# Retention: scores two gate gemms ahead, and each head finished in the gate gemm behind its own

### Which function is being tuned?

```python
RET_HEADS, RET_QK_DIM, RET_V_DIM = 4, 256, 512
# u: (256, 1024) normed input; h: the residual; q, k, v and gate z: parts of u @ ret_w_in
q, k = rotary(q), rotary(k)
for each head:
    s = (q @ k.T) / 16 * decay            # 256 x 256, a decay for each direction of time
    o = s @ v                             # 256 x 512
    o = rmsnorm(o) * silu(z)              # over the head's 512 values; z is the head's gate
y = concat(heads) @ ret_w_out             # 2048 -> 1024
h = h + rmsnorm(y) * gain
```

### Which lines change?

The scores of heads 1, 2 and 3 move into g0 at (0,2), g0 at (1,2) and g1 at (0,2), on TensorE and on VectorE. The finish of heads 0, 1 and 2 moves to (1,2) of g1, g2 and g3, on VectorE and ScalarE, each with its copy of the sums and a load of the table for Ln and Exp. Only head 3 is finished in the output gemm, at (0,5), and its sums are taken at (0,4) there instead of (0,6).

```diff
+        SCORES_AT = {(0, 0, 2): 1, (0, 1, 2): 2, (1, 0, 2): 3}
 # TensorE
                     for j, k in gemm(f"{r}.g{hd}", R67, R67, 0, 2048):
                         if hd and (j, k) == (1, 0):
                             head_sums(hd - 1)
-                    if hd < 3:
-                        scores(hd + 1)
+                        if (hd, j, k) in SCORES_AT:
+                            scores(SCORES_AT[hd, j, k])
...
                 for j, k in gemm(r + ".o", R03, RB, 0, 4096):
-                    if (j, k) == (0, 6):
+                    if (j, k) == (0, 4):
                         head_sums(3)
 # VectorE
                     for j, k in walk(name):
-                        if hd == 3 and j == 0 and k in (1, 5):
-                            finish(k // 4)
+                        if (hd, j, k) in SCORES_AT:
+                            scores(SCORES_AT[hd, j, k])
+                        if hd and (j, k) == (1, 2):
+                            finish(hd - 1)
                         if k == 7:
                             scaled_to(name, j, GT, hd * 1024)
-                    if hd < 3:
-                        scores(hd + 1)
                     gated(r, hd, O[:, hd * 1024:(hd + 1) * 1024], GT[:, hd * 1024:(hd + 1) * 1024])
...
                 for j, k in to_post(r + ".o", n + 1):
-                    if j == 0 and k in (1, 6):
-                        finish(2 + k // 4)
+                    if (j, k) == (0, 5):
+                        finish(3)
 # ScalarE
                     for j, k in walk(name):
-                        if hd == 3 and j == 0 and k in (1, 5):
-                            if k == 1:
-                                logs()
-                            finish(k // 4)
-                        if hd and (j, k) == (0, 7):
+                        if hd and (j, k) == (1, 2):
                             sd(hd - 1)
+                            logs()
+                            finish(hd - 1)
...
                 for j, k in to_post(r + ".o", n + 1):
-                    if (j, k) == (0, 1):
-                        finish(2)
-                    if (j, k) == (0, 6):
+                    if (j, k) == (0, 5):
                         sd(3)
                         finish(3)
```

### What did one profiled run look like?

How to read it: one execution, slowest core, us unless ns; L and a number is a source line. 1 busy time by engine, 2 the same in 40 slices (tenths; PEclk the granted TensorE clock), 3 DMA queues, 4 the chain that set the end, 5 groups by cost and what they waited for, 6 DMA issues and landing times. The chain is left out here.

```text
span 2618.8 us, 49844 instructions
## 1 busy us (share of the span) xinstructions
PE 2572.3 (98%) x21518; PEld 2485.7 (95%) x21518; DVE 1763.3 (67%) x2231; ACT 1379.0 (53%) x1834; POOL 0.2 (0%) x4
## 2 busy tenths in 40 slices
PE   9999999999999999999999999999999999999998
PEld 9999999999998999999999999789989999999998
DVE  7668766656768756676756875477555885756774
ACT  5546645454468464545446544364465554446543
POOL 0000000000000000000000000000000000000000
PEclk9999999999999999999999999999999999999999
DMA  7554545555653344555544555645543555544554
GB/s 273 178 194 161 174 146 193 193 193 193 194 170 115 117 154 146 195 193 178 192 147 161 178 193 181 183 152 194 196 142 125 185 195 190 178 156 151 178 194 134
DMA packets 135162, 456.01 MB, mean 174 GB/s; under 512 B 20512, under 2 KB 26272, under 8 KB 134816
## 3 DMA queue, kind: packets, MB, share of 16 engines
q1 hardware_dynamic: 134800, 452.69, 53.2%
q10 hardware_dynamic: 144, 0.14, 0.0%
HBM read 450.15 MB, written 2.62 MB: 173 GB/s over the span
## 5 line engine op out<-in xcount | busy, mean ns | idle before, releaser
L280 PE MATMUL B<-R,WH 128*128 128x256 f32 x10432 | 2025.7, 279 | 15.4 <-DVE WL L1050 5.0
L280 PEld LDWEIGHTS B<-R,WH 128*128 128x128 f32 x10432 | 1656.9, 189 | 30.4 <-issue 10.8
L1045 DVE TENSOR_TENSOR WL<-SL,WH 128x1024 fp32r<-128x1024 f32 x835 | 1005.8, 1223 | 604.7 <-ACT WH L2132 603.2
L280 PE MATMUL B<-R,WL 128*128 128x256 f32 x4480 | 1241.5, 277 | 0.0
L2132 ACT ACTIVATE WH<-SL 128x1024 fp32r<-128x1024 f32 x835 | 861.9, 1053 | 465.1 <-PE B L280 439.3
L280 PEld LDWEIGHTS B<-R,WL 128*128 128x128 f32 x4480 | 845.8, 189 | 0.0
L280 PE MATMUL B<-RB,WH 128*128 128x256 f32 x1984 | 547.8, 276 | 0.3 <-DVE WL L1045 0.3
L280 PE MATMUL B<-RB,WL 128*128 128x256 f32 x1728 | 476.9, 276 | 0.0
L280 PEld LDWEIGHTS B<-RB,WH 128*128 128x128 f32 x1984 | 372.4, 188 | 0.6 <-DVE WL L1045 0.5
L280 PEld LDWEIGHTS B<-RB,WL 128*128 128x128 f32 x1728 | 324.3, 188 | 0.0
L280 PE MATMUL B<-WH,R 128*128 128x512 f32 x480 | 157.0, 398 | 0.0
(11 more groups left out here) (299 smaller groups left out, 1401.1 us busy)
## 6 DMA issues: line engine op xcount, KB each, us to landing
SL<-in_w SPq DMA_DIRECT2D x835, 512.0 KB, 3.4
CP<-in_cp SPq DMA_DIRECT2D x5, 768.0 KB, 6.5
BIG<-c_hp SPq DMA_DIRECT2D x12, 284.0 KB, 5.4
c_hp<-BIG SPq DMA_DIRECT2D x4, 288.0 KB, 4.6
PG<-c_hp SPq DMA_DIRECT2D x4, 284.0 KB, 5.3
PG<-in_mem SPq DMA_DIRECT2D x1, 1024.0 KB, 6.0
PK<-in_pk SPq DMA_DIRECT2D x1, 614.5 KB, 9.4
XG<-in_xT SPq DMA_DIRECT2D x1, 512.0 KB, 7.5
```

What stands on the lines that cost most here:

```text
L280: return p.matmul(o, left, right, start=first, stop=final, skip_group_check=True)
L1045: v.tensor_tensor(WL[t % NRAW][:, :], SL[t % NRAW][:, :], WH[t % NSPL][:, :].bitcast(F32), ALU.subtract).then_inc(s_lo, 1)
```

### What were the times without the change?

| what | value |
| --- | --- |
| median of 3 runs | 2619.69 us (2616.86 to 2624.18) |
| profiled execution | 2620.55 us, span 2618.8 us |
| TensorE matmul busy | 2572.3 us, 98% of the span |
| VectorE busy | 1763.3 us, 67% |
| ScalarE busy | 1379.0 us, 53% |
| granted TensorE clock | 0.995 of full speed |

### What was expected?

The prediction took the kernel to be bound by TensorE, busy for 98% of the span. Its terms, -4.7 + 1.2 + 1.0 = -2.5 us, gave 2617.2 us, with 2611 to 2623 as the range.

### Did it help?

The edit hardly moved the run time (+0.17%).

The changed kernel takes 2625.16 us in the median of 20 runs (2621.43 to 2627.68), the kernel before 2620.12 us in as many. The two medians lie 5.0 us apart; the ratio, 1.0017 with a 95% interval of 1.0011 to 1.0023, puts the loss at 4.5 us (2.9 to 6.0), where 2.5 us faster was forecast. The profiled execution took 2624.33 us, its span is 2622.5 us.

The account below looks back on a forecast made before the run.

Parts of the forecast that it names:

- the cuts: Three more places per layer where scores cut into the gemms: 0.2 us a time, 1.2 us for six.
- The gain: Output gemm, both retention layers: TensorE's two waits per layer for low halves were to go, 4.7 us less.
- The step that failed: Gate gemms after the first: a finish held late delays the next square and its sums by some 2 us.
- the room: Time before TensorE takes a head's sums in a gate gemm; a delay of some 2 us about uses it up.
- The term put at 1 us: Allowance for all delay that finishes in the gate gemms after the first bring to squares and sums: 1 us.
- The tail that was named: Later two gate gemms: finishes and table loads delay sums beyond the room, 12 us, ending at 2628 us; slower by over 0.3%: 0.07.

### Why was the prediction wrong?

**The cause.** A head's finish, put into the next gate gemm, lies on ScalarE's and VectorE's queues ahead of the square of the following head, whose additions TensorE's sums need. The two engines then need 17.65 us from head to head, TensorE 15.1 us, and TensorE waits 0.84 us for the sums of head 1 and 2.6 us for those of head 2 in each layer: 6.8 us of new waits for 4.7 us saved. With the table loads (and the Silu) taken out of the gate gemms and all else in place, the two engines' turn fell to 16.38 us, the waits to 2.2 us, and the kernel to 2617.89 us, beside 2619.37 us for the kernel before. That shows that the longer turn makes the waits. They are not the whole loss: in the profiled run new waits of 7.0 us (with 0.25 us for the sums of head 3) in place of 4.7, a fall of TensorE's clock behind one of them (1.64 us) and the cuts (0.29 us) make 4.2 us of the 4.34 us by which the two layers grew.

**The gain was right.** The prediction expected both waits for the low halves in each output gemm to go, 4.7 us. Not one of them is left.

**The cuts were mis-sized, by little.** The prediction charged 0.2 us for each of six new switches between kinds of matmul, 1.2 us. With the scores alone moved, the two layers took 0.29 us more, 0.05 us a switch; that kernel's time, 2620.76 us, differs from the one before by less than the measurement can tell. The slower pair behind a score is real, but what it loses is won ahead of it: eight fp32 matmuls by themselves hold TensorE for 1.54 us until the next one starts (1324.54 to 1326.08), while they add 1.73 us to a longer stretch (24 take 4.99 us in the kernel before, 16 take 3.26 us after).

**The step that failed** was that the finish "delays the next square and its sums by some 2 us, which about uses up the room", with 1 us allowed for it in all. It set one delay against one head's room, as if each head met it afresh. But the finish is part of a turn that starts where the last one ended: the lag is carried on, and the question was which of two turns is longer. The room was 3.0 us, and it was there once: the first turn of 18.67 us used it up, and the next, 17.65 us against TensorE's 15.1, was paid in full. The term put at 1 us measured 7.0 us of waits and, in the profiled run, 1.64 us of clock. The prediction named the multiplies, copies and subtractions of the finish, but added up no turn with its queues and handovers. ScalarE took the sums of head 1 only 3.6 us after TensorE had made them, because a Silu and a weight tile stood ahead in its queue and VectorE's two weight tiles stood ahead of that Silu; and ScalarE waited 1.6 us for VectorE's scale. The scores' move made it worse on the other side: with about 1.7 us of scores out of each of the later turns (16.56 us from sums to sums before, 14.83 us with the scores alone moved), TensorE came to the sums earlier. Where a head's scores were put back into one turn, that turn took 16.6 us and waited for nothing; the next, without scores, took 15.0 us and waited 2.50 us.

**The tail that was named came true in kind, not in size.** The prediction's strongest way to the other side was just this delay, at 3 us in four places, 12 us in all. It came to 0.84 and 2.6 us in each of the two layers. Its chance was put at 0.07 for a loss over 0.3%; the loss is 0.17%, inside the band of 0.3% but outside the range of 2611 to 2623 us.

**What nobody priced** is the clock. In the profiled run one of the two waits of 2.6 us was followed by 3.4 us at 0.52 of the clock, which cost 1.64 us; the other was not. The spread of the 20 runs fits: the eight whose mean granted clock is 0.995 or 0.996 took 2621.4 to 2623.1 us, in the median 1.9 us more than the kernel before; the ten at 0.993 took 2625.0 to 2627.7 us, 7.1 us more. The medians of all runs lie 5.0 us apart, so more than half of that goes with the clock. No run of the kernel before, of the 30 beside the experiments, was under 0.995. That the runs at 0.993 lost their clock at these waits is inferred from the one trace, not seen in each: falls come and go elsewhere too (from 845 to 850 us the profiled execution of the kernel before went at 0.66 of the clock, that of the changed kernel at 1.00), and two falls of 1.64 us would not make up the whole difference.

### What carries over to other kernels?

When work is moved into a loop that two side engines share with the bottleneck, compare turn with turn: add up one full round of the side engines, with queue order and handovers, and hold it against the bottleneck's round after the change, not before it. Moving the meeting place later is no cure by itself: with the sums of heads 0 to 2 taken 2.7 us later, the lag came out at the sums of head 3, which had stayed, and the kernel took 2627.46 us, 2.3 us above the change in the median (the intervals of the two ratios overlap). Whether moving all four would have helped was not run. And taking work out of the bottleneck's round uses up the slack that the others lived on: with the scores gone from it, TensorE's round here went from 16.56 to 14.83 us. An estimate from these rounds: with the finishes moved and the scores left in place, TensorE's 16.56 us would still be 1.1 us short of the 17.65 us of the other two; that was not run either.

### What did the runs show of the hardware?

Whether the granted clock falls after a wait of TensorE is not told by the length of the wait alone. In the changed kernel a wait of 2.56 us was followed by a fall to 0.52, one of 2.59 us by none. With one head's scores in each gate gemm, waits of 2.50 and 2.51 us were both followed by a fall (0.58 and 0.71 over the next 3.4 us). With the sums taken later, a wait of 1.91 us was followed by a fall in one layer (0.65 over the next 3.4 us) and by none in the other, and one of 2.96 us by a fall (0.62). After the waits of 0.8 to 1.4 us in these layers the clock did not fall in any trace here.

A table load costs what its own row shows. With both loads of each head taken out of the gate gemms, the turn of ScalarE and VectorE lost 1.27 us (17.65 to 16.38 us), one load of 1.28 us; the other had lain in a wait. On the page "ScalarE: Activation LUTs" (What ACT_TABLE_LOAD costs) the Trainium skill gives about 1283 ns for the load and about 1380 ns more for a drain. The load's length agrees; no such drain shows here, where the Ln began at 1373.19 us, just as the load from 1371.90 us ended, and the measured 1.27 us decides.
